# A transformer layer on one core: earlier delta slices, a three-term output product, and a shifted last store in the expert loop

## The edit

The solve slices of batches 1 and 2 move one step up. The output product splits `yT` and `w_out` into high and low parts and sums three fp32r terms; `w_out` comes in eight rows of 512 KB through two raw buffers, and the loads of `x` go to the GpSimd queue. In the expert loop both blocks' rows are asked for before any weights, ScalarE copies the outputs out of PSUM alone (128x1024), and block 1's output is copied and stored in the next iteration, the last one after the loop; `ys` gets one more block, its blocks shift by one, and the combine phase reads with shifted indices.

```diff
-FILL = {-1: (1, 19, 23), 0: (1, 23, 26), 1: (1, 26, 29), 2: (1, 29, 32), 3: (2, 1, 19), 4: (2, 19, 25), 5: (2, 25, 29), 6: (2, 29, 32)}
+FILL = {-1: (1, 19, 25), 0: (1, 25, 29), 1: (1, 29, 32), 2: (2, 1, 19), 3: (2, 19, 25), 4: (2, 25, 29), 5: (2, 29, 32)}
# phase_out, SyncE (x1 is now kept in a ring of four tiles, loaded with x by GpSimd)
-sp.dma_start(wo[:, :, :], g.w_out.rearrange("(k p) n -> p k n", p=P)).then_inc(e.w_loaded, 16)
+for k in range(KD):
+    if k >= 2:
+        sp.wait_ge(e.wo_low_done, k - 1)
+    sp.dma_start(wo_raw[:, k % 2], g.w_out[k * P:(k + 1) * P, :]).then_inc(e.wo_loaded[k % 2], 16)
# phase_out, TensorE, for each tile t (j = 0, 1; after row_kept >= 8)
-            for j in range(2):
-                for k in range(KD):
-                    i = pe.matmul(g.ps[:, 2 * (t % 2) + j, :], g.yT[:, k, t * P:(t + 1) * P], wo[:, k, 512 * j:512 * j + 512], start=(k == 0), stop=(k == KD - 1))
+            pe.wait_ge(e.y_low_done, t + 1)
+            for k in range(KD):
+                if t == 0:
+                    pe.wait_ge(e.wo_low_done, k + 1)
+                yh, yl = y_high[:, t % 2, k, :], y_low[:, k, t * P:(t + 1) * P]
+                for j in range(2):
+                    wh, wl = wo_high[:, k, 512 * j:512 * j + 512], wo_low[:, k, 512 * j:512 * j + 512]
+                    out = g.ps[:, 2 * (t % 2) + j, :]
+                    pe.matmul(out, yh, wh, start=(k == 0), stop=False)
+                    pe.matmul(out, yh, wl, start=False, stop=False)
+                    i = pe.matmul(out, yl, wh, start=False, stop=(k == KD - 1))
# phase_out, ScalarE (ahead of the loop: y_split(0), the eight wo_high copies, y_split(1))
+        def y_split(t):
+            if t >= 2:
+                act.wait_ge(e.y_done, t - 1)
+            act.activation(y_high[:, t % 2], g.yT[:, :, t * P:(t + 1) * P], ACT.Copy).then_inc(e.y_high_done, 1)
             act.activation(h2[:, t, :], x1r[:, t % 4], ACT.Square, accum_out=ss[:, t:t + 1]).then_inc(e.sq_done, 1)
+            if t + 2 < NL:
+                y_split(t + 2)
             act.wait_ge(e.ms_done, t + 1)
# phase_out, VectorE
+        y_rest(0)
         for n, mc in enumerate(SUMS):
             dve.wait_ge(e.row_summed, n + 1)
             dve.tensor_copy(g.modb[:, mc * MCH:(mc + 1) * MCH], g.ps[:, n, :]).then_inc(e.row_kept, 1)
+            dve.wait_ge(e.wo_high_done, n + 1)
+            dve.tensor_tensor(wo_low[:, n, :], wo_raw[:, n % 2], wo_high[:, n, :].bitcast(F32), ALU.subtract).then_inc(e.wo_low_done, 1)
...
             dve.tensor_tensor(x1, x1, h2[:, t, :], ALU.add).then_inc(e.x1_done, 1)
+            if t + 2 < NL:
+                y_rest(t + 2)   # y_low = yT - y_high, 128x1024
             if t:
                 keep(t - 1)
# phase_experts, SyncE
                 for s in range(2):
+                    sp.wait_ge(e.x_free[s], j + 1)
+                    sp.dma_start(xt[s][:, :], one3(xs, 2 * j + s)).then_inc(e.x_loaded[s], 16)
+                for s in range(2):
                     i = 2 * j + s
-                    sp.wait_ge(e.x_free[s], j + 1)
-                    sp.dma_start(xt[s][:, :], one3(xs, i)).then_inc(e.x_loaded[s], 16)
# phase_experts, TensorE, ahead of the transposes of block s
-                    pe.wait_ge(e.y_act[s], j + 1)
-                    pe.wait_ge(e.y_dve[s], j + 1)
+                    pe.wait_ge(e.y_kept[s], j + 1)
# phase_experts, ScalarE (y_copy: one ACT.Copy of 128x1024 from PSUM; y_store: one DMA)
-                high(0)
+                for q in range(3):
+                    high(q)
+                act.wait_ge(e.w_used, PAIR * j + PAIR)
+                act.wait_ge(e.y_free[1], 16 * j + 16)
+                y_copy(1)
                 x_copy(0)
-                high(1)
-                high(2)
+                high(3)
+                act.wait_ge(e.y_kept[1], j + 1)
+                y_store(1, 2 * j)
                 x_copy(1)
...
+                used(act, 19, j)
+                act.wait_ge(e.y_free[0], 16 * j + 16)
                 y_copy(0)
-                y_store(0)
-                y_copy(1)
-                y_store(1)
+                act.wait_ge(e.y_kept[0], j + 2)
+                y_store(0, 2 * j + 1)
# phase_experts, VectorE
-                low(0)
+                for q in range(3):
+                    low(q)
                 x_rest(0)
-                low(1)
-                low(2)
+                low(3)
+                low(4)
                 x_rest(1)
...
-                y_rest(0)
-                y_rest(1)
```

More of the change, by code:

```diff
@@ L1732, in phase_out @@
     sb = lambda n, s, d=F32: ctx.enter_context(nc.sbuf_tensor("ou_" + n, s, d))
-    wo = sb("wo", [P, KD, D])
-    xt = sb("xt", [P, 2, D])
-    junk = sb("junk", [P, D])
+    at = lambda n, s, d, offset: nc.alloc_sbuf_tensor_at("ou_" + n, s, d, offset=offset).ap()
+    wo_high = sb("wo_high", [P, KD, D], F32R)
+    wo_low = at("wo_low", [P, KD, D], F32R, g.z_at)
+    wo_raw = at("wo_raw", [P, 2, D], F32, g.hT_at + 4 * NL * D)
+    y_high = sb("y_high", [P, 2, KD, P], F32R)
+    y_low = at("y_low", [P, KD, S], F32R, g.yT_at)
+    x1r = at("x1r", [P, 4, D], F32, g.z_at + 4 * KD * D)
     ss = sb("ss", [P, NL])
@@ L1749, in _ @@
     def _(sp):
-        sp.dma_start(wo[:, :, :], g.w_out.rearrange("(k p) n -> p k n", p=P)).then_inc(e.w_loaded, 16)
[L1751 to L1756, removed]
+        for k in range(KD):
+            if k >= 2:
+                sp.wait_ge(e.wo_low_done, k - 1)
+            sp.dma_start(wo_raw[:, k % 2], g.w_out[k * P:(k + 1) * P, :]).then_inc(e.wo_loaded[k % 2], 16)
         for t in range(NL):
             sp.wait_ge(e.x1_done, t + 1)
-            sp.dma_start(g.x1_dram[t * P:(t + 1) * P, :], g.x1[:, t, :]).then_inc(e.x1_stored, 16)
-        sp.wait_ge(e.x1_stored, 16 * NL)
+            sp.dma_start(g.x1_dram[t * P:(t + 1) * P, :], x1r[:, t % 4]).then_inc(e.x1_stored[t % 4], 16)
+        for s in range(4):
+            sp.wait_ge(e.x1_stored[s], 16 * NL // 4)
+    @block.gpsimd
+    def _(pool):
+        pool.dma_start(a2[:, :], g.norm2_g.partition_broadcast(P)).then_inc(e.w_loaded, 16)
+        pool.dma_start(wr[:, :, :], g.w_router.rearrange("(k p) n -> p k n", p=P)).then_inc(e.w_loaded, 16)
+        for t in range(NL):
+            if t >= 4:
+                pool.wait_ge(e.x1_stored[t % 4], 16 * (t // 4))
+                pool.wait_ge(e.h2_done, t - 3)
+            pool.dma_start(x1r[:, t % 4], g.x[0, t * P:(t + 1) * P, :]).then_inc(e.x_loaded[t % 4], 16)
     @block.tensor
@@ L1767, in _ @@
         pe.wait_ge(e.row_kept, NM)
-        pe.wait_ge(e.w_loaded, 48)
         def route(t):
             pe.wait_ge(e.h2_done, t + 1)
+            if t == 0:
+                pe.wait_ge(e.w_loaded, 32)
             if t:
@@ L1805, in keep @@
             act.activation(g.scores[:, t, :], g.ps[:, 6, 0:NEXP], ACT.Sigmoid).then_inc(e.scored, 1)
+        def y_split(t):
+            if t >= 2:
+                act.wait_ge(e.y_done, t - 1)
+            act.activation(y_high[:, t % 2], g.yT[:, :, t * P:(t + 1) * P], ACT.Copy).then_inc(e.y_high_done, 1)
+        y_split(0)
+        for k in range(KD):
+            act.wait_ge(e.wo_loaded[k % 2], 16 * (k // 2 + 1))
+            act.activation(wo_high[:, k, :], wo_raw[:, k % 2], ACT.Copy).then_inc(e.wo_high_done, 1)
+        y_split(1)
         for t in range(NL):
             act.wait_ge(e.x1_done, t + 1)
-            if t:
-                act.wait_ge(e.sq_done, t)
-            act.activation(junk[:, :], g.x1[:, t, :], ACT.Square, accum_out=ss[:, t:t + 1]).then_inc(e.sq_done, 1)
+            act.activation(h2[:, t, :], x1r[:, t % 4], ACT.Square, accum_out=ss[:, t:t + 1]).then_inc(e.sq_done, 1)
+            if t + 2 < NL:
+                y_split(t + 2)
             act.wait_ge(e.ms_done, t + 1)
@@ L1820, in _, with y_rest @@
         dve.memset(ones[:, :], 1.0).then_inc(e.ones_made, 1)
+        def y_rest(t):
+            dve.wait_ge(e.y_high_done, t + 1)
+            dve.tensor_tensor(y_low[:, :, t * P:(t + 1) * P], g.yT[:, :, t * P:(t + 1) * P], y_high[:, t % 2].bitcast(F32), ALU.subtract).then_inc(e.y_low_done, 1)
+        y_rest(0)
         for n, mc in enumerate(SUMS):
@@ L1823, in _ @@
             dve.tensor_copy(g.modb[:, mc * MCH:(mc + 1) * MCH], g.ps[:, n, :]).then_inc(e.row_kept, 1)
-        dve.wait_ge(e.w_loaded, 48)
+            dve.wait_ge(e.wo_high_done, n + 1)
+            dve.tensor_tensor(wo_low[:, n, :], wo_raw[:, n % 2], wo_high[:, n, :].bitcast(F32), ALU.subtract).then_inc(e.wo_low_done, 1)
+        y_rest(1)
+        dve.wait_ge(e.w_loaded, 32)
         dve.wait_ge(e.row_kept, NM)
@@ L1836, in _ @@
             dve.wait_ge(e.y_done, t + 1)
-            x1 = g.x1[:, t, :]
-            dve.tensor_tensor(x1, g.ps[:, 2 * (t % 2):2 * (t % 2) + 2, :].rearrange("p a b -> p (a b)"), g1, ALU.mult).then_inc(e.y_read, 1)
+            x1 = x1r[:, t % 4]
```

(69 more changed lines are left out.)

## The computation

```python
# gated delta rule: per chunk of 128 tokens and direction a unit triangular solve, then a recurrence
u = lax.linalg.triangular_solve(lhs, v * beta[..., None], left_side=True, lower=True, unit_diagonal=True)
w = lax.linalg.triangular_solve(lhs, kb * jnp.exp(G)[..., None], left_side=True, lower=True, unit_diagonal=True)
def step(S, xs):
    v_new = u_c - jnp.einsum('bhcd,bhde->bhce', w_c, S)
    o = jnp.einsum('bhcd,bhde->bhce', qd_c, S) + jnp.einsum('bhij,bhje->bhie', qk_c, v_new)
    S = S * gl_c[..., None, None] + jnp.einsum('bhcd,bhce->bhde', kd_c, v_new)
# output product, residual, second norm, router
y = jnp.sum(gates * proj, axis=2) @ w_out
x = x + g1 * y
h2 = modulate(rmsnorm(x, norm2_g), sh2, sc2)
# experts, in blocks of 128 rows of one expert
def expert_block(args):
    xb, e = args
    return (jax.nn.silu(xb @ w_g[e]) * (xb @ w_u[e])) @ w_d[e]
```

## The kernel as it stood

| | before |
|---|---|
| median of the timed runs | 2766.35 us |
| the profiled execution, and its span | 2770.15 us, 2768.2 us |
| TensorE busy / VectorE busy / ScalarE busy | 2096.3 / 1470.4 / 888.0 us |
| mean granted TensorE clock (share of full) | 0.848 |
| `FILL` slices of batch 1 (29 to 31) and copy, start to end | 1079.64 to 1089.5 us |
| same slices of the step before (26 to 28), end | 1065 us |
| first and last product of the output phase start | 1879.0 us, 2058.8 us |
| one VectorE op on 128x1024 / one ScalarE copy | 1.22 / 1.06 us |
| two fp32r 128x512 matmuls of the experts, start to start, at full clock | 0.23 us |
| expert iterations, weight load to weight load, only the second block new | 45.5 us (2270.46 to 2315.91) |
| the same, both blocks new | 46.7 us (2442.13 to 2488.83) |

### One profiled run, no edit

One profiled execution on the slowest core, in us unless ns is written; L12 is line 12 of the kernel. 1 busy time (PEld: TensorE's weight loads), 2 busy tenths in 40 slices (PEclk: granted clock), 3 DMA queues, 4 the chain that ended last, 5 costly groups with the idle time before them and its releaser, 6 DMA issues. The chain is left out here.

```text
span 2768.2 us, 29393 instructions
## 1 busy us (share of the span) xinstructions
PE 2096.3 (76%) x10232; PEld 1619.5 (59%) x10232; DVE 1470.4 (53%) x2086; ACT 888.0 (32%) x1395; POOL 327.8 (12%) x388
## 2 busy tenths in 40 slices
PE   5988797788784246765989999987870787888780
PEld 1877575577343245754458888863440576767670
DVE  1445465687444575754032444442223687878685
ACT  4332133566013311111021121101120566666570
POOL 0000221000000333421010222220002000000002
PEclk8998799799895567767999999998885899989895
DMA  6221561210100532111232333322014545597738
GB/s 229 71 32 23 148 203 35 65 35 18 31 15 9 135 75 49 41 35 58 74 98 86 86 86 86 86 66 77 20 69 162 204 181 182 180 346 286 271 114 318
DMA packets 220953, 303.48 MB, mean 110 GB/s; under 512 B 71196, under 2 KB 139692, under 8 KB 218796
## 3 DMA queue, kind: packets, MB, share of 16 engines
q1 hardware_dynamic: 188240, 233.89, 25.9%
q0 software_dynamic: 15136, 45.76, 5.9%
q10 hardware_dynamic: 17472, 22.42, 2.4%
HBM read 233.78 MB, written 61.47 MB: 107 GB/s over the span
## 5 line engine op out<-in xcount | busy, mean ns | idle before, releaser
L1607 PE MATMUL ps<-me_h_high,me_w_high 128*128 128x512 f32 x512 | 199.5, 390 | 0.0
L1608 PE MATMUL ps<-h_low,me_w_high 128*128 128x512 f32 x512 | 199.4, 390 | 0.0
L1609 PE MATMUL ps<-me_h_high,me_w_low 128*128 128x512 f32 x512 | 199.2, 389 | 0.0
L2114 PE MATMUL ps<-ex_w_high,ex_x_high 128*128 128x512 f32 x384 | 162.5, 423 | 45.1 <-DVE ex_x_low L2241 45.1
L2235 DVE TENSOR_TENSOR ex_w_low<-ex_Wg,ex_w_high 128x1024 fp32r<-128x1024 f32 x96 | 116.2, 1220 | 83.6 <-ACT ex_w_high L2171 81.1
L2115 PE MATMUL ps<-ex_w_low,ex_x_high 128*128 128x512 f32 x384 | 158.3, 412 | 0.0
L2116 PE MATMUL ps<-ex_w_high,ex_x_low 128*128 128x512 f32 x384 | 157.6, 410 | 0.0
L1646 ACT ACTIVATE me_gs<-ps 128x1024 f32<-128x1024 f32 x32 | 32.9, 1027 | 358.7 <-PE ps L1609 358.7
L2171 ACT ACTIVATE ex_w_high<-ex_Wg 128x1024 fp32r x96 | 100.5, 1060 | 134.0 <-DMA ex_Wg<-moe_w_gate 70.8
L1791 PE MATMUL ps<-ou_wo,yT 128*128 128x512 f32 x256 | 128.4, 666 | 6.6 <-DMA ou_wr<-w_router 6.6
L1689 DVE TENSOR_TENSOR region<-me_gs,ps 128x1024 f32<-128x1024 f32 x24 | 29.3, 1222 | 172.4 <-ACT me_gs L1646 172.4
(11 more groups left out here) (422 smaller groups left out, 4698.5 us busy)
## 6 DMA issues: line engine op xcount, KB each, us to landing
ex_Wg<-moe_w_gate SPq DMA_DIRECT2D x16, 2048.0 KB
ex_Wu<-moe_w_up SPq DMA_DIRECT2D x16, 2048.0 KB, 10.6
ex_Wd<-moe_w_down SPq DMA_DIRECT2D x16, 2048.0 KB, 9.1
xs<-region SPq DMA_DIRECT2D x16, 1024.0 KB, 10.4
me_w_raw<-w_in SPq DMA_DIRECT2D x32, 512.0 KB, 4.8
ex_xt<-xs SPq DMA_DIRECT2D x24, 512.0 KB, 9.9
ys<-ex_yo ACTq DMA_DIRECT2D x24, 512.0 KB, 6.4
region<-w_mod POOLq DMA_DIRECT2D x43, 256.0 KB, 3.3
```

The lines of the kernel that those rows point to most:

```text
L1607: pe.matmul(g.ps[:, s + j, :], wh, h_high[:, k, cols], start=(k == 0), stop=False)
L1608: pe.matmul(g.ps[:, s + j, :], wh, h_low[:, k, cols], start=False, stop=False)
L1609: i = pe.matmul(g.ps[:, s + j, :], wl, h_high[:, k, cols], start=False, stop=(k == KD - 1))
L2114: pe.matmul(out, x_high[s][:, k, :], wh, start=(k == 0), stop=False)
```

## Measured

New time over old: 0.9661, so faster.

The changed kernel takes 2674.89 us (median of 4 runs, 2672.43 to 2677.75) against 2767.88 us; the ratio is 0.9661, 95% interval 0.9636 to 0.9687. The profiled execution has a span of 2675.9 us at a mean granted clock of 0.858.

The account below looks back on a forecast made before the run. Three phases between barriers, so effects add, with TensorE held by waits for solved batches, ScalarE's turnaround and rows, and the output chain. Delta -41, experts -33 and +1, output +7 give -66 us: 2700 us, 80% range 2668 to 2728.

Parts of the forecast that it names:

- Delta phase: Delta steps: solving batches 1 and 2 one step earlier covers TensorE's 19.6 us store-and-load idle, twice; 41 us off.
- a premise that does not carry the sum: Delta steps: TensorE and VectorE alternate, a fill slice adds its full length, and the solve work stays the same.
- Experts, later store: Expert loop boundaries: leaving the store for the next iteration wins perhaps 1.3 us at each of 11, 14 us.
- The term that was too small: Expert loop: ScalarE's turnaround starts some 3 us earlier, before three weight copies and a 128x1024 copy count against it.
- Experts, row tiles first: Expert loads: removes 9.75 us in the first iteration and about 1.2 us in each of some 8, together 19 us.
- the step that failed in sign: Output phase: cheaper product, but later start and longer chain, with the period staying 25.8 us; 7 us added.
- a later start: Output phase: eight weight rows pass two buffers, and TensorE waits for all row copies, behind seven splits.
- a longer chain: Output phase: `y_split` and `y_rest` lengthen the chain from product to logits by 2.5 us in most tiles.
- The store behind the loop: Experts: the last store after the loop gives back 1 us.
- The way to end slower that the prediction named: Output phase costs 40 us, delta load still waits, ScalarE's turnaround does not shrink: 2785 us; slower overall had 0.02.

## Looking back

### Why the prediction was right in direction and range, and 25 us short

The forecast was 2700 us, with a range of 2668 to 2728; the kernel took 2674.89 us, 93 us less than before, where 66 us were forecast.

**The main cause is two waits taken off the path, in two phases, about 42 us each.** In the delta phase TensorE no longer sits idle while VectorE ends the solve of a batch and while the batch goes to DRAM and comes back (43.3 us less in the trace; with the solve slices moved one step up and nothing else, the kernel took 2726.45 us against 2769.74). In the experts ScalarE's way around the loop runs beside TensorE's last chunks (of 41.5 us less, 36.3 came with the later store alone, 9.0 with the row tiles ahead of the weights alone).

**Delta phase, right in what to move and in size, with a premise that does not carry the sum.** The prediction said that a batch was ready just when the next step wanted it, that TensorE sat idle for the store and the load back, 19.6 us twice, and that one step of lead covers this, 41 us. The slices alone took the delta steps from 305.7 to 264.7 us. But the round trip is less than half of the 19.6 us. In the trace before, TensorE goes idle at 1078.9 us, VectorE's last slices of the batch run from 1079.64 to 1089.5, and only then come the stores and the loads back, which let TensorE go on at 1098.52:

```profile
1089.50 0.81 SPq L1026 DMA_DIRECT2D yd<-modb  x2
1093.47 5.54 SPq L1000 DMA_DIRECT2D gd_U<-yd  x12
```

So 10.5 us of each stretch are the solve and 9.0 us the round trip. The prediction also said that a fill slice adds its full length and that the solve work stays; by that, one step of lead would have saved the two round trips alone, 18 us and the small waits behind them. The 41 us came out because that premise was wrong: once nobody waits for the batch, the slices run beside TensorE's products of the step. With the slices two steps up in place of one, the step that lost its 10 us of slices became 4.4 us shorter (25.0 to 20.7 us). That the size fits is in part luck. The same run left the time at 2677.5 us: what counts is that the round trip fits into a step's other work (14.2 us from the end of the batch to the product that needs it, in the changed kernel) and not how early a batch is ready. The two 512 KB stores took 3.1 us each (median) from issue to landing in the list of DMA issues. The Trainium skill, "DMA: Bandwidth & Descriptors", section "Anatomy of one DMA", gives about 2.0 us fixed plus the bytes at 436 GB/s for a transfer on the gpsimd path, 3.2 us for 512 KB as an estimate by that page; the trace, on SyncE's queue, agrees.

**Experts, later store: right in mechanism, the step that failed is its size.** The prediction saw that ScalarE's return from the loop's end was what TensorE waited for, but counted 1.3 us a boundary: a turnaround that starts 3 us earlier, less three weight copies and the output copy that now precede the split of the rows. Measured with the later copy and store alone: 3.3 us at each of 11 boundaries (507.9 to 471.4 us), 36.5 instead of 14 us, of which 2.8 us a boundary lie between the transposes and the first product. The term that was too small is the earlier start. ScalarE's last store of an iteration went out 1.1 us behind TensorE's last product before and goes out 4.0 us ahead of that product's end now, 5.1 us and not 3; so ScalarE was back 0.3 us after that product instead of 5.0, and of these 4.7 us the extra work took back about 2.2. The gap between the end of that store's issue and the next weight copy is 3.6 us at the boundary looked at before (2335.21 to 2338.79) and 3.9 us after (2263.96 to 2267.88), 3.5 to 4.7 and 3.7 to 4.8 us over the 11 boundaries, and nothing that ScalarE needs comes as late as its end (in the changed kernel the weights of the next copy had landed over 9 us before it, and the product that frees its slot had ended 4 us before): it was moved, not removed. The Trainium skill, "Runtime: NRT & Kernel Launch", section "Instruction fetch mechanics", says that a taken branch to code outside the fetched pages stalls for a fetch. That would fit such a gap at a loop's end, but the trace does not bear it out: it lists packets of the instruction queues earlier and later, and none between 2130 and 2620 us, where all 11 boundaries of the changed kernel lie. ScalarE also reads four table values there, which TensorE, in the same loop with no gap, does not; no run took them out, so the cause of the gap stays open.

**Experts, row tiles first: half right.** The first iteration was to gain 9.75 us and gained 7.4 (55.4 to 48.0 us with this part alone). The 8 iterations with two new experts were to gain 1.2 us each and gained none: at the boundary looked at, the 3.75 us wait for the rows went, and the wait for the split rows grew from 2.81 to 7.20 us, because ScalarE was not back yet. Two waits in a row on one engine were one wait on another. In the changed kernel, the order of loads has little left to do: with the late store alone the 11 later iterations took 471.4 us, with both 473.3 us; what it gives is the first iteration, 49.8 us with both against 56.9 with the late store alone.

**Output phase: the step that failed in sign.** The prediction added 7 us: a later start, and a loop whose shorter products are eaten by a longer chain, so that its period of 25.8 us stays. The start was worse than said, 11.2 us (16.2 to 27.4 us to the first product), because the eighth row copy stood behind seven splits; moving the copies ahead gave 10.2 us back. The loop was better than said: the chain from transposes to logits grew from 5.9 to 7.5 us, not by 2.5, while the last product fell from 16.6 to 13.7 us, and the period of the middle tiles, 25.1 to 25.9 us before, to 23.8 or 23.9 us; from the first product to the last router product it took 195.9 us before and 182.2 us after. Together -2.5 us, and three other traces with the old output phase took 209.5 to 210.1 us against 209.6 now, so its effect is nil within what those traces scatter. That is where the gain of the three-term product went: 13 us won in the loop, 11 us lost at the start. Putting the splits of `yT` behind the router's work gave 6.7 us in this phase. The two repairs were not run together.

**The rest.** The store behind the loop was to cost 1 us; the stretch from the last wait for `ex_h_low` to the first gather shrank from 21.6 to 20.4 us. Why is not shown. The way to end slower that the prediction named (2785 us) did not come: no wait for a batch was left, ScalarE's return did move, and the output phase did not grow. About 5 us of the measured 93 lie in code that did not change, and such stretches scatter as much between traces. Forecast against trace: delta -41 and -43.3, experts -32 and -41.5, output +7 and -2.5, elsewhere 0 and -5.

### What to carry to other kernels

When a producer's result travels through DRAM and is asked for the moment it is ready, one slot of lead takes away the whole idle stretch, here 19.6 us: the round trip (9.0 us) and the end of the producer's own work (10.5 us), which then runs beside the consumer's. A second slot is worth nothing. Split the idle row into these two before pricing it, and check that the round trip fits into a slot's other work. At a loop's end, look for the engine whose turnaround nothing covers, and let its last duty fall into the next iteration, so that it turns around while the bottleneck still computes; before pricing the removal of one wait, look at what the next instruction on that engine would wait for. When a matrix product is made cheaper by preparing its operands, the preparation is queued somewhere: keep it behind what the product's start and the serial chain after it need (row copies, router), which here was worth 10.2 and 6.7 us.

### What the runs showed that was not expected

- ScalarE needs 3.5 to 4.8 us from the end of its last DMA issue in an iteration to its first copy in the next, before the change and after, though what the copy needs is there. TensorE passes the same boundary without a gap (its transposes start at 2267.59 us, when the last product ends).
- A wait of 11.26 us stands in the first iteration of the changed kernel, since the output copy that frees PSUM for the second block's transposes comes behind three weight copies even when there is no output yet, and the first of these waits for the first expert's weights; the first iteration took 49.8 us there and 48.0 us with only the rows first.

```profile
2100.52 1.94 PE L2143 MATMUL ps<-ident,ex_xt 128*128 128x128 f32 x8 [11.26 <-ACT ex_yo L2205]
```
